# Spreading 1/rms by a repeated stationary column, and the normalised input made by VectorE alone, in small pieces

## The chip, the cores and the metric

The kernel runs as one launch on all 8 cores of one Trainium2 chip. Every core has its own share of the tokens (128 of the 1024 prompt tokens and 8 of the 64 sample tokens, 136 in all) and works on them to the end without talking to the others. The metric is the device time in microseconds of the slowest core. TensorE (PE in the profile) multiplies matrices, and PEld is its loading of the stationary operand. VectorE (DVE), ScalarE (ACT) and GpSimd (POOL) work element by element, and SyncE (SP) starts transfers.

## The reference

One step of a layer with three parts, each normalised before and after. `h = rms_norm(x, g)` multiplies each token by `1/sqrt(mean(x*x) + 1e-6)` and each feature by a gain.

1. Mix: an input projection of 1024 features, top-k sparse attention beside a gated spatial part, an output projection `w_o`, then `x = x + rms_norm(cat @ w_o, g_mix_post)`.
2. Memory attention: `q = rms_norm(x, g_mem_pre) @ w_mq` (4 heads of 128), softmax over 256 memory tokens, output projection `w_mo`, then `x = x + rms_norm(o @ w_mo, g_mem_post)`. The memory's own values are `rms_norm(mem, g_mem_kv) @ w_mv`.
3. Feed-forward: `x = x + rms_norm(square(relu(rms_norm(x, g_ffn_pre) @ w1)) @ w2, g_ffn_post)` with 4096 hidden features.

Everything is float32.

## The kernel before

**Layout.** All activations lie transposed: features on the 128 partitions, in `KD` = 8 blocks, tokens (`OWN` = 136) along the free dimension. One projection of 128 output features is 8 matmuls that add up in PSUM, each with a 128x128 block of weights as stationary operand and 128x136 of activations moving (`features`, line 1206). In the trace a float32 matmul is two records. Three outputs of 136 columns fit in a PSUM bank (`PER_BANK` = 3).

**Five norms.** The part around the change runs from the mix output (line 1465) to the end. It has five token norms: n_mix (of the mix output), n_mem (of x, ahead of memory attention), n_mo (of the memory output), n_ffn (of x, ahead of the feed-forward) and n_y (of the last output). Each (`TokenNorm`) goes through the same chain of steps, each on another engine and released by a semaphore:

- ScalarE squares (lines 885, 890), and VectorE adds the squares over the blocks (line 143). For n_mo and n_y it adds six blocks, and TensorE takes the other two itself.
- TensorE adds over the partitions (`pe_sums`, line 153): one column for the 128 prompt tokens, one for the last 128 of the 136 columns. So the sums lie with tokens on partitions.
- VectorE makes the mean (line 160), and GpSimd raises it to -1/2 (`pool_power`, line 165), into `rs`.
- VectorE multiplies the identity by `rs` into a diagonal, 128 and 8 columns (`dve_diag`, lines 170 and 171).
- TensorE multiplies a block of ones by this diagonal (`pe_spread`, line 176). That puts 1/rms of every token on all partitions, in bank 6.
- VectorE copies it to SBUF as `rb` (`dve_copy`, line 181).

**Folded norms.** A norm behind a part and the norm ahead of the next part overlap. The next part's input without its own 1/rms is `g_pre * (x + g_post * result * rb)`. GpSimd forms `xgp` = `g_pre * x` ahead of time (`gained`, line 664), and VectorE forms `ogg` = `result * g_post * g_pre` and `og` = `result * g_post` (lines 1088 and 1089). Once `rb` is there, `y_g = ogg * rb + xgp` is the input. VectorE does blocks 0 to 3 (`front`, lines 1097 and 1102: two products of two blocks each, then two additions), and GpSimd blocks 4 to 7 in the same way (`back`, lines 673 and 679). `residual` (lines 1109 and 1113) then brings x itself up to date on VectorE. The second norm's 1/rms is applied only to what comes out of the projection: to the queries (line 1125) and in the relu (line 1152).

**Order on TensorE.** Each engine's program is a fixed list. Between steps of the norms TensorE is given work that doesn't depend on them: the memory values (`memory_v`, line 1457, two outputs of 8 matmuls of 512 columns) around n_mix and n_mem, and filler matmuls without use (`keep_warm(2, 7)`, line 1168) around the spread of n_mo. The four query tiles and the up-projection's tiles are done one after another, 8 blocks each. In the first tile, TensorE waits before each block until `y_g` has it (`input_ready`, line 1475). Weights come in pairs of tiles of 1 MB, into slots that are freed by the matmuls that used them, from SyncE's queue.

**Order on GpSimd.** `gained` for n_mix waits for the last attention scores (line 682), runs, and is followed by the power and `back` of n_mix, the store of a part of the memory values, the power of n_mem, `gained` for n_mo (line 692, once x is up to date), the power and `back` of n_mo, and two more powers.

Of the kernel before, what the change touches and what calls it, by code (L numbers as in the profile page):

```python
# [20 lines left out]
ALU = mybir.AluOpType  # L21
# [4 lines left out]
P = 128  # L26
D = 1024
KD = D // P
SEQ, DEC, PAST = 1024, 64, 256
OWNP, OWNS = SEQ // NCORES, DEC // NCORES  # L30
# [92 lines left out]
class TokenNorm:  # L123
# [3 lines left out]

    NAMES = ("added", "sums", "mean", "power", "diag", "spread", "ready")

    def __init__(self, c, name, n, sems, squares, added):  # L130


        self.c, self.col, self.count, self.pieces, self.blocks = c, 2 * n, n + 1, squares, added
        self.squares = c.sem(f"{name}_squares")
        self.added, self.sums, self.mean, self.power, self.diag, self.spread, self.ready = sems
# [31 lines left out]
    def dve_diag(self, dve):  # L167
        c = self.c
        dve.wait_ge(self.power, self.count)
        dve.tensor_scalar(c.diag[:, 0:P], c.ident[:], c.rs[:, 0:1], None, ALU.mult)  # L170
        dve.tensor_scalar(c.diag[:, P:OWN], c.ident[:, P - OWNS:P], c.rs[:, 1:2], None, ALU.mult).then_inc(self.diag, 1)

    def pe_spread(self, pe):
        c = self.c
        pe.wait_ge(self.diag, self.count)
        pe.matmul(c.ps[:, 6, 0:OWN], c.ones[:], c.diag[:], start=True, stop=True).then_inc(self.spread, 1)
# [7 lines left out]
class Residual:  # L184

    NAMES = ("scaled", "kept", "front_t", "front", "back_t", "back", "added_t", "added")

    def __init__(self, n, sems):  # L190

        self.before, self.scaled_before = 2 * n, 2 * -(-KD // PER_BANK) * n
        self.scaled, self.kept, self.front_t, self.front, self.back_t, self.back, self.added_t, self.added = sems
# [11 lines left out]
def build_program(nc):  # L205
# [18 lines left out]
    with ExitStack() as stack:  # L224
# [9 lines left out]
        c.ms, c.rs, c.diag, c.rb, c.sq_sum = (  # L234
            m.put("ms", [P, 2]), m.put("rs", [P, 2]), m.put("diag", [P, OWN]), m.put("rb", [P, OWN]), m.put("sq_sum", [P, OWN]))
# [236 lines left out]
        with nc.Block() as block:  # L472
# [86 lines left out]
            def _(pool):  # L559
# [101 lines left out]
                def gained(gain, ready, count, r):  # L661

                    pool.wait_ge(ready, count)
                    pool.tensor_tensor(xgp[:], x[:], spread_gain(g[:, gain, :], 0, KD), ALU.mult).then_inc(r.kept, 2)

                def back(norm, r):

                    pool.wait_ge(norm.ready, norm.count)
                    for n in range(2):
                        s = slice(KD // 2 + 2 * n, KD // 2 + 2 * n + 2)  # L670
                        if n == 0:
                            pool.wait_ge(r.scaled, r.scaled_before + 2 * len(RESULT_BANKS))
                        pool.tensor_tensor(ogg[:, s, :], ogg[:, s, :], c.rb[:].unsqueeze(1).broadcast_to([P, 2, OWN]), ALU.mult).then_inc(r.back_t, 1)
                    for n in range(2):
                        s = slice(KD // 2 + 2 * n, KD // 2 + 2 * n + 2)
                        pool.wait_ge(r.back_t, r.before + n + 1)
                        if n == 0:
                            pool.wait_ge(r.kept, r.before + 2)
                        pool.tensor_tensor(y_g[:, s, :], ogg[:, s, :], xgp[:, s, :], ALU.add).then_inc(r.back, 1)


                pool.wait_ge(att_mm, HEADS)
                pool.wait_ge(s_mm, 1)
# [3 lines left out]
                back(n_mix, r_mix)  # L687
# [234 lines left out]
            def _(dve):  # L922
# [146 lines left out]
                def factors(norm):  # L1069
# [21 lines left out]
                def front(norm, r):  # L1091

                    dve.wait_ge(norm.ready, norm.count)
                    dve.wait_ge(r.scaled, r.scaled_before + 2 * len(RESULT_BANKS))
                    for n in range(2):
                        s = slice(2 * n, 2 * n + 2)
                        dve.tensor_tensor(ogg[:, s, :], ogg[:, s, :], spread(2), ALU.mult).then_inc(r.front_t, 1)
                    dve.wait_ge(r.kept, r.before + 2)
                    for n in range(2):
# [22 lines left out]
                dve.wait_ge(n_mem.ready, n_mem.count)  # L1122
# [23 lines left out]
                dve.wait_ge(n_ffn.ready, n_ffn.count)  # L1146
# [13 lines left out]
            def _(pe):  # L1160
# [45 lines left out]
                def features(t, src, out, o, size, ready=None):  # L1206
                    wait_tile(pe, t)
                    for n in range(KD):
                        if ready is not None:

                            input_ready(ready, n)
# [257 lines left out]
                memory_v(0, 3, 6)  # L1469
# [187 lines left out]
```

## Time and profile before

| | |
|---|---|
| median of 2 runs | 442.55 us (441.96 to 443.15) |
| profiled execution | 421.05 us |
| its span, slowest core | 419.3 us |
| spans of the 8 cores | 414.6 to 419.3 us |
| TensorE busy | 399.9 us (95%) |
| VectorE / ScalarE / GpSimd busy | 206.6 / 105.5 / 93.6 us |

The span runs from the first to the last instruction of a core; the time of the profiled execution includes what lies around it. Times in the rows are microseconds from the span's start, on the slowest core, unless they are marked ns. A line such as `PE L1212 MATMUL ps<-y_g,w` names engine, line of the kernel, operation, and output and inputs. `x64` is the number of records. In square brackets is the idle time of the engine ahead of the group, and what ended it.

### The profile page before, as it was taken

To read this page: it belongs to the slowest core of one execution; us is meant where nothing else is said; L and a number is where in the kernel's file an instruction comes from. 1 tells how busy PE (TensorE), PEld (TensorE's weight loads), DVE (VectorE), ACT (ScalarE), POOL (GpSimd) and SP (SyncE) were. 2 spreads that over 40 slices of the span, in tenths; PEclk is the share of its full clock that TensorE was granted. 3 is DMA by queue.
4 is the path that set the end of the run, shared out by engine and by line. 5 is a ranking of instruction groups with operands and counts; after the bars stand their busy time and mean duration, and the time that the engine had idled before them with its cause. 6 is when DMAs were issued, how large, how long until landed. Compare 5 with 4: busy or idle time off the path is not lost.

```text
span 419.3 us, 6433 instructions; the slowest of 8 cores (414.6 to 419.3 us)
## 1 busy us (share of the span) xinstructions
PE 399.9 (95%) x2752; PEld 347.3 (83%) x2752; DVE 206.6 (49%) x318; ACT 105.5 (25%) x190; POOL 93.6 (22%) x91
## 2 busy tenths in 40 slices
PE   6999999999999999999999988998999999999993
PEld 6999989576588889984698947698899999999992
DVE  1978111699999999965622276437310110000203
ACT  3755222743600362015530101410010110000000
POOL 1433128358199520010100042004000000000000
PEclk9899999999999999999999999989999999999997
DMA  7799051440531806993000842393289897879501
GB/s 185 258 289 313 7 188 58 162 105 0 202 100 40 274 1 220 290 359 119 2 2 2 238 165 62 125 300 124 100 301 299 266 294 258 289 259 329 216 0 55
DMA packets 19965, 71.84 MB, mean 171 GB/s; under 512 B 1984, under 2 KB 2640, under 8 KB 19936
## 3 DMA queue, kind: packets, MB, share of 16 engines
q1 hardware_dynamic: 19504, 70.33, 50.8%
q0 software_dynamic: 432, 1.10, 0.8%
q8 instruction: 22, 0.36, 0.4%
q14 instruction: 7, 0.06, 0.0%
HBM read 69.77 MB, written 1.65 MB: 170 GB/s over the span
## 4 chain that ended last, share of the span: by engine, by line
PE 51%; issue 38%; DVE 5%; POOL 2%; DMA 2%; ACT 1%; SPq 0%; DVEq 0%; POOLq 0%
PE ps L1297 11%; PE ps L1196 9%; PE ps L1212 9%; PE ps L1221 6%; PE ps L1378 2%; PE ps L1528 2%; DMA x_in<-x_t 2%; PE ps L1350 2%; PE ps L1263 1%; PE ps L1353 1%; PE ps L1388 1%; DVE sq_sum L143 1%; PE ps L1319 1%; DVE og L1109 1%; POOL rs L165 1%
## 5 line engine op out<-in xcount | busy, mean ns | idle before, releaser
L1212 PEld LDWEIGHTS ps<-y_g,w 128*128 128x128 f32 x384 | 44.9, 190 | 1.4 <-issue 1.0
L1212 PE MATMUL ps<-y_g,w 128*128 128x136 f32 x384 | 45.6, 279 | 0.4 <-DVE y_g L1102 0.2
L165 POOL TENSOR_TENSOR rs<-ms,neg_half 128x2 f32<-128x2 f32 x5 | 3.5, 704 | 185.8 <-DVE ms L160 185.8
L990 DVE MAX8 best<-work 128x8 f32<-128x1024 f32 x32 | 39.3, 1228 | 1.1
L992 DVE MATCH_REPLACE8 work<-best,work 128x1024 f32<-128x1024 f32 x32 | 38.7, 1208 | 0.0
L1556 PE MATMUL ps<-h_t,w 128*128 128x136 f32 x320 | 37.6, 279 | 0.0
L1556 PEld LDWEIGHTS ps<-h_t,w 128*128 128x128 f32 x320 | 37.3, 190 | 0.0
L1152 DVE SCALAR_TENSOR_TENSOR relu_h<-ps,rb 128x408 f32<-128x408 f32 (+1 forms) x11 | 6.2, 569 | 42.2 <-PE ps L1212 42.1
L885 ACT ACTIVATE sq<-ps 128x408 f32<-128x408 f32 (+1 forms) x9 | 4.3, 473 | 86.9 <-PE ps L1556 57.4
L1297 PE MATMUL ps<-w_hi,x_hi 128*128 128x512 f32 x64 | 25.3, 396 | 0.0
L1297 PE MATMUL ps<-w_lo,x_hi 128*128 128x512 f32 x64 | 25.2, 394 | 0.0
L1297 PE MATMUL ps<-w_hi,x_lo 128*128 128x512 f32 x64 | 25.2, 394 | 0.0
L1212 PE MATMUL ps<-y_g,w_more 128*128 128x136 f32 x192 | 23.3, 280 | 1.4 <-DVE y_g L1102 1.2
L1212 PEld LDWEIGHTS ps<-y_g,w_more 128*128 128x128 f32 x192 | 22.6, 190 | 1.7 <-issue 1.4
L1212 PE MATMUL ps<-h_own,w 128*128 128x136 f32 x192 | 22.8, 279 | 0.0
L1556 PE MATMUL ps<-h_t,w_more 128*128 128x136 f32 x192 | 22.7, 279 | 0.0
L1212 PEld LDWEIGHTS ps<-h_own,w 128*128 128x128 f32 x192 | 22.5, 190 | 0.1
L1556 PEld LDWEIGHTS ps<-h_t,w_more 128*128 128x128 f32 x192 | 22.5, 190 | 0.0
L143 DVE TENSOR_REDUCE sq_sum<-sq 128x136 f32<-128x1088 f32 (+1 forms) x5 | 9.6, 1915 | 25.8 <-ACT sq L885 23.5
L1089 DVE TENSOR_TENSOR og<-ps,gains_sb 128x408 f32<-128x408 f32 (+1 forms) x9 | 4.7, 527 | 34.9 <-ACT sq L885 34.9
L918 ACT ACTIVATE h_t<-relu_h 128x408 f32<-128x408 f32 (+1 forms) x11 | 5.8, 533 | 52.0 <-DVE relu_h L1152 52.0
L571 POOL TENSOR_TENSOR w_lo<-w,w_hi 128x1024 fp32r<-128x1024 f32 x6 | 14.3, 2397 | 14.1 <-ACT w_hi L706 14.0
(257 smaller groups left out, 753.5 us busy)
## 6 DMA issues: line engine op xcount, KB each, us to landing
w<-w_tiles SPq DMA_DIRECT2D x39, 1024.0 KB, 7.6
w_more<-w_tiles SPq DMA_DIRECT2D x16, 1024.0 KB, 6.5
x_in<-x_t SPq DMA_DIRECT2D x5, 740.0 KB, 8.7
x_in_w<-x_t SPq DMA_DIRECT2D x2, 740.0 KB, 9.2
m_in<-m_t SPq DMA_DIRECT2D x2, 512.0 KB, 6.4
x<-x_own SPq DMA_DIRECT2D x1, 544.0 KB, 14.4
o_y<-x SPq DMA_DIRECT2D x2, 272.0 KB, 2.2
work<-adm SPq DMA_DIRECT2D x1, 512.0 KB, 6.3
```

What stands on the lines that cost most here:

```text
L143: dve.tensor_reduce(out=c.sq_sum[:], in_=c.sq[:, 0:self.blocks, :].rearrange("p k n -> p n k"), axis=AX.X, op=ALU.add).then_inc(self.added, 1)
L571: pool.tensor_tensor(w_lo[s][:], tile(SPLIT[n]), w_hi[s][:].bitcast(F32), ALU.subtract).then_inc(lo_done, 1)
L990: dve.max(out=best[:], in_=work[:]).then_inc(topped, 1)
L992: dve.match_replace(out=work[:], in_to_replace=best[:], in_values=work[:], imm_value=TAKEN).then_inc(topped, 1)
L1196: last = pe.matmul(ps[:, b, first:first + size], wp[:, n, j * P:(j + 1) * P], xp[:, n, o:o + size], start=(n == 0 and i == 0 and first == ...
L1212: last = pe.matmul(out, tile(t)[:, n * P:(n + 1) * P], src[:, n, o:o + size], start=(n == 0), stop=(n == KD - 1))
L1221: last = pe.matmul(out_of(b)[:, 0:size], wp[SPLIT_SLOT[n]][:, kb * P:(kb + 1) * P], xp[:, kb, o:o + size], start=(kb == 0 and i == 0), sto ...
L1297: last = pe.matmul(ps[:, chunk_bank(first + j), :], xp[:, kb, DEC + j * P:DEC + (j + 1) * P], wp[s][:, cols], start=(kb == 0 and i == 0), ...
L1350: last = pe.matmul(ps[:, chunk_bank(chunk_at("zv", 0)), :], xp[:, kb, X_OWN:ALL - OWNS], wp[s][:], start=(kb == 0 and i == 0), stop=(kb == ...
L1378: done = pe.matmul(ps[:, 2 * (1 - e) + b, :], q[r, p, 0:OWNP], k[r, p, b * 512:(b + 1) * 512], start=True, stop=True)
L1528: last = pe.matmul(ps[:, b, s], tile(t)[:, o:o + P], om[:, kb, :], start=(kb == 0), stop=(kb == MH - 1))
L1556: last = pe.matmul(ps[:, b, s], tile(t)[:, kb * P:(kb + 1) * P], h_t[:, f, :], start=(f == 0), stop=(f == NF - 1))
```

## The change

- The diagonal goes. TensorE takes the column `rs` itself as stationary operand, repeated 128 times by an access pattern of stride zero, and the identity as moving operand. That takes two matmuls, one of 128 columns and one of 8, as there are two columns in `rs`.
- VectorE reads the result from PSUM (`fresh`) in the normalisation and the residual. The copy to `rb` stays for n_mem and n_ffn alone.
- `back` goes. VectorE normalises all eight blocks, in pieces of 1, 1, 2, 2 and 2 blocks, a piece's product always ahead of the addition of the piece before.
- TensorE takes the four query tiles, and the first three tiles of the up-projection, block by block: block 0 of all tiles, then block 1, waiting ahead of each piece (`features_by_block`).
- Memory values are distributed anew: four matmuls instead of three ahead of the sums of n_mix, one and one instead of two between sums and spread, one instead of three behind the spread, one more behind the queries.
- On GpSimd, `gained` for n_mix waits for the attention result and the gating (`cat_done`, `gate_done`), and `gained` for n_mo for the softmax of memory attention (`mem_norm`). Both come later than before.

```diff
--- before.py
+++ after.py
@@ -164,16 +164,11 @@
         pool.wait_ge(self.mean, self.count)
         pool.tensor_tensor(c.rs[:], c.ms[:], c.neg_half[:, 0:2], ALU.pow).then_inc(self.power, 1)
 
-    def dve_diag(self, dve):
-        c = self.c
-        dve.wait_ge(self.power, self.count)
-        dve.tensor_scalar(c.diag[:, 0:P], c.ident[:], c.rs[:, 0:1], None, ALU.mult)
-        dve.tensor_scalar(c.diag[:, P:OWN], c.ident[:, P - OWNS:P], c.rs[:, 1:2], None, ALU.mult).then_inc(self.diag, 1)
-
     def pe_spread(self, pe):
         c = self.c
-        pe.wait_ge(self.diag, self.count)
-        pe.matmul(c.ps[:, 6, 0:OWN], c.ones[:], c.diag[:], start=True, stop=True).then_inc(self.spread, 1)
+        pe.wait_ge(self.power, self.count)
+        pe.matmul(c.ps[:, 6, 0:P], c.rs[:, 0:1].broadcast_to([P, P]), c.ident[:], start=True, stop=True)
+        pe.matmul(c.ps[:, 6, P:OWN], c.rs[:, 1:2].broadcast_to([P, P]), c.ident[:, P - OWNS:P], start=True, stop=True).then_inc(self.spread, 1)
 
     def dve_copy(self, dve):
         c = self.c
@@ -185,12 +180,14 @@
-    NAMES = ("scaled", "kept", "front_t", "front", "back_t", "back", "added_t", "added")
+    NAMES = ("scaled", "kept", "front_t", "front", "added_t", "added")
+    PIECES = ((0, 1), (1, 2), (2, 4), (4, 6), (6, 8))
     def __init__(self, n, sems):
-        self.before, self.scaled_before = 2 * n, 2 * -(-KD // PER_BANK) * n
-        self.scaled, self.kept, self.front_t, self.front, self.back_t, self.back, self.added_t, self.added = sems
+        self.before, self.scaled_before, self.front_before = 2 * n, 2 * -(-KD // PER_BANK) * n, len(self.PIECES) * n
+        self.kept_count = n + 1
+        self.scaled, self.kept, self.front_t, self.front, self.added_t, self.added = sems
 class Core:
@@ -661,37 +657,19 @@
                 def gained(gain, ready, count, r):
 
                     pool.wait_ge(ready, count)
-                    pool.tensor_tensor(xgp[:], x[:], spread_gain(g[:, gain, :], 0, KD), ALU.mult).then_inc(r.kept, 2)
-
-                def back(norm, r):
-
-                    pool.wait_ge(norm.ready, norm.count)
-                    for n in range(2):
-                        s = slice(KD // 2 + 2 * n, KD // 2 + 2 * n + 2)
-                        if n == 0:
-                            pool.wait_ge(r.scaled, r.scaled_before + 2 * len(RESULT_BANKS))
-                        pool.tensor_tensor(ogg[:, s, :], ogg[:, s, :], c.rb[:].unsqueeze(1).broadcast_to([P, 2, OWN]), ALU.mult).then_inc(r.back_t, 1)
...
-                        pool.tensor_tensor(y_g[:, s, :], ogg[:, s, :], xgp[:, s, :], ALU.add).then_inc(r.back, 1)
-
-
-                pool.wait_ge(att_mm, HEADS)
-                pool.wait_ge(s_mm, 1)
+                    pool.tensor_tensor(xgp[:], x[:], spread_gain(g[:, gain, :], 0, KD), ALU.mult).then_inc(r.kept, 1)
+
+                pool.wait_ge(cat_done, 1)
+                pool.wait_ge(gate_done, 2)
                 pool.wait_ge(stored, 16 * (NSTORES - 1))
                 gained(G_MEM_PRE, x_own_in, 16, r_mix)
                 n_mix.pool_power(pool)
-                back(n_mix, r_mix)
                 pool.wait_ge(mv_out, 1)
                 pool.dma_start(o_mv, mv[0:OWNM, 0, :]).then_inc(stored, 16)
                 n_mem.pool_power(pool)
-                pool.wait_ge(r_mix.back, r_mix.before + 2)
+                pool.wait_ge(mem_norm, MH + 1)
                 gained(G_FFN_PRE, r_mix.added, r_mix.before + 2, r_mo)
                 n_mo.pool_power(pool)
-                back(n_mo, r_mo)
                 n_ffn.pool_power(pool)
                 n_y.pool_power(pool)
                 pool.wait_ge(stored, 16 * NSTORES)
@@ -1071,11 +1049,15 @@
-                    norm.dve_diag(dve)
-                    norm.dve_copy(dve)
+                    if norm.pieces == 1:
+                        norm.dve_copy(dve)
+
+                def fresh(n):
+
+                    return ps[:, 6, 0:OWN].unsqueeze(1).broadcast_to([P, n, OWN])
@@ -1090,23 +1072,31 @@
                 def front(norm, r):
-                    dve.wait_ge(norm.ready, norm.count)
                     dve.wait_ge(r.scaled, r.scaled_before + 2 * len(RESULT_BANKS))
-                    for n in range(2):
-                        s = slice(2 * n, 2 * n + 2)
-                        dve.tensor_tensor(ogg[:, s, :], ogg[:, s, :], spread(2), ALU.mult).then_inc(r.front_t, 1)
-                    dve.wait_ge(r.kept, r.before + 2)
-                    for n in range(2):
-                        s = slice(2 * n, 2 * n + 2)
-                        dve.wait_ge(r.front_t, r.before + n + 1)
-                        dve.tensor_tensor(y_g[:, s, :], ogg[:, s, :], xgp[:, s, :], ALU.add).then_inc(r.front, 1)
+                    dve.wait_ge(r.kept, r.kept_count)
+                    dve.wait_ge(norm.spread, norm.count)
+                    def times(n):
+                        a, b = r.PIECES[n]
+                        dve.tensor_tensor(ogg[:, a:b, :], ogg[:, a:b, :], fresh(b - a), ALU.mult).then_inc(r.front_t, 1)
+                    def plus(n):
+                        a, b = r.PIECES[n]
+                        dve.wait_ge(r.front_t, r.front_before + n + 1)
+                        dve.tensor_tensor(y_g[:, a:b, :], ogg[:, a:b, :], xgp[:, a:b, :], ALU.add).then_inc(r.front, 1)
+                    times(0)
+                    for n in range(1, len(r.PIECES)):
+                        times(n)
+                        plus(n - 1)
+                    plus(len(r.PIECES) - 1)
                 def residual(norm, r):
-                    dve.wait_ge(norm.ready, norm.count)
+                    dve.wait_ge(norm.spread, norm.count)
                     for n in range(2):
                         s = slice(n * KD // 2, (n + 1) * KD // 2)
-                        dve.tensor_tensor(og[:, s, :], og[:, s, :], spread(KD // 2), ALU.mult).then_inc(r.added_t, 1)
+                        dve.tensor_tensor(og[:, s, :], og[:, s, :], fresh(KD // 2), ALU.mult).then_inc(r.added_t, 1)
                     for n in range(2):
                         s = slice(n * KD // 2, (n + 1) * KD // 2)
                         dve.wait_ge(r.added_t, r.before + n + 1)
@@ -1466,23 +1453,30 @@
                     b, s = own_slot((2, 3, 4), n)
                     features(T_WO + n, cat, ps[:, b, s], 0, OWN).then_inc(wo_mm, 1)
-                memory_v(0, 3, 6)
+                memory_v(0, 3, 7)
                 n_mix.pe_sums(pe)
-                memory_v(0, 6, KD).then_inc(mv_mm, 1)
+                memory_v(0, 7, KD).then_inc(mv_mm, 1)
+                memory_v(1, 0, 1)
                 n_mix.pe_spread(pe)
-                memory_v(1, 0, 3)
-                def input_ready(r, kb):
-                    pe.wait_ge(r.front if kb < KD // 2 else r.back, r.before + kb % (KD // 2) // 2 + 1)
-                for n in range(MH):
-                    b, s = own_slot((1, 3), n)
-                    last = features(T_MQ + n, y_g, ps[:, b, s], 0, OWN, ready=r_mix if n == 0 else None)
-                last.then_inc(mq_mm, 1)
+                memory_v(1, 1, 2)
+                def features_by_block(r, t, slots):
+                    for n in range(len(slots)):
+                        wait_tile(pe, t + n)
+                    for kb in range(KD):
+                        ready = [a for a, b in r.PIECES]
+                        if kb in ready:
+                            pe.wait_ge(r.front, r.front_before + ready.index(kb) + 1)
+                        for n, (b, s) in enumerate(slots):
+                            last = pe.matmul(ps[:, b, s], tile(t + n)[:, kb * P:(kb + 1) * P], y_g[:, kb, :], start=(kb == 0 and s.start == 0), stop=(kb == KD - 1), skip_group_check=True)
+                    return last
+                features_by_block(r_mix, T_MQ, [own_slot((1, 3), n) for n in range(MH)]).then_inc(mq_mm, 1)
+                memory_v(1, 2, 3)
                 n_mem.pe_sums(pe)
-                memory_v(1, 3, 4).then_inc(mv_mm, 1)
-                memory_v(1, 4, 5)
+                memory_v(1, 3, 5).then_inc(mv_mm, 1)
                 n_mem.pe_spread(pe)
                 memory_v(1, 5, 6)
                 pe.wait_ge(mq_done, 2)
@@ -1537,8 +1531,10 @@
                     size = min(PER_BANK, NF - n * PER_BANK)
                     if n >= 3:
                         pe.wait_ge(up_relu, n - 2)
-                    for i in range(size):
-                        last = features(T_W1 + n * PER_BANK + i, y_g, ps[:, (2, 4, 7)[n % 3], i * OWN:(i + 1) * OWN], 0, OWN, ready=r_mo if n + i == 0 else None)
+                    if n == 0:
+                        last = features_by_block(r_mo, T_W1, [own_slot((2,), i) for i in range(PER_BANK)])
+                    for i in range(size if n else 0):
+                        last = features(T_W1 + n * PER_BANK + i, y_g, ps[:, (2, 4, 7)[n % 3], i * OWN:(i + 1) * OWN], 0, OWN)
                     last.then_inc(up_mm, 1)
                     if n == 0:
                         n_ffn.pe_sums(pe)
```

## Rows read from the trace of the kernel before

**Rows 1.** The page, busy us, share of the span, instructions.

```profile
PE 399.9 (95%) x2752; PEld 347.3 (83%) x2752; DVE 206.6 (49%) x318; ACT 105.5 (25%) x190; POOL 93.6 (22%) x91
```

**Rows 2.** Timeline, first norm: start, length (us), engine, line, operation, [idle before].

```profile
240.66 2.74 PE L1457 MATMUL ps<-w_more,h_m 128*128 128x512 f32 x6
...
244.14 0.61 PE L153 MATMUL ps<-ones,sq_sum 128*128 128x1 f32 x4 [0.74 <-DVE sq_sum L143]
...
246.41 0.40 PE L176 MATMUL ps<-diag,ones 128*128 128x136 f32 x2
...
246.84 0.30 DVE L181 COPY rb<-ps 128x136 f32<-128x136 f32 x1 [0.64 <-PE ps L176]
...
248.46 1.92 DVE L1102 TENSOR_TENSOR y_g<-ogg,xgp 128x272 f32<-128x272 f32 x2
...
249.60 8.04 PE L1212 MATMUL ps<-y_g,w 128*128 128x136 f32 x64 [0.23 <-DVE y_g L1102]
```

**Rows 3.** Timeline, residual and second norm.

```profile
250.29 1.91 DVE L1109 TENSOR_TENSOR og<-og,rb 128x544 f32<-128x544 f32 x2
...
254.65 2.13 DVE L143 TENSOR_REDUCE sq_sum<-sq 128x136 f32<-128x1088 f32 x1 [1.18 <-ACT sq L890]
...
257.48 0.50 PE L153 MATMUL ps<-ones,sq_sum 128*128 128x1 f32 x4
...
258.27 0.72 POOL L165 TENSOR_TENSOR rs<-ms,neg_half 128x2 f32<-128x2 f32 x1 [6.74 <-DVE ms L160]
...
258.97 1.99 POOL L664 TENSOR_TENSOR xgp<-x,gains_sb 128x1088 f32<-128x1088 f32 x1
...
259.02 2.03 DVE L170 TENSOR_SCALAR diag<-ident,rs 128x128 f32<-128x128 f32 x1 [0.84 <-POOL rs L165]
...
261.25 0.50 PE L176 MATMUL ps<-diag,ones 128*128 128x136 f32 x2 [1.44 <-DVE diag L171]
...
262.96 1.99 PE L1493 MATMUL ps<-mk,q_m 128*128 128x256 f32 x8 [0.36 <-DVE q_m L1125]
```

**Rows 4.** Timeline, third norm, first bank of the up-projection, fourth norm.

```profile
283.96 1.81 PE L1168 MATMUL ps<-ident,ones 128*128 128x128 f32 x14
...
285.60 0.48 PE L176 MATMUL ps<-diag,ones 128*128 128x136 f32 x2
...
288.88 6.19 PE L1212 MATMUL ps<-y_g,w_more 128*128 128x136 f32 x48 [1.24 <-DVE y_g L1102]
...
296.10 0.61 PE L153 MATMUL ps<-ones,sq_sum 128*128 128x1 f32 x4 [1.03 <-DVE sq_sum L143]
```

**Rows 5.** Timeline, last norm and final products.

```profile
411.92 0.70 POOL L165 TENSOR_TENSOR rs<-ms,neg_half 128x2 f32<-128x2 f32 x1 [114.24 <-DVE ms L160]
...
413.13 0.50 PE L176 MATMUL ps<-diag,ones 128*128 128x136 f32 x2 [1.49 <-DVE diag L171]
...
414.07 1.36 DVE L1109 TENSOR_TENSOR og<-og,rb 128x544 f32<-128x544 f32 x2
```

**Rows 6.** Tile rb: shortest/median/longest ns, first and last start, forms.

```profile
L1109 DVE TENSOR_TENSOR og<-og,rb x6: 712/722/1277, 250.3 to 414.7; 128x544 f32<-128x544 f32 x6
...
L1097 DVE TENSOR_TENSOR ogg<-ogg,rb x4: 442/722/1003, 247.2 to 286.8; 128x272 f32<-128x272 f32 x4
...
L1125 DVE TENSOR_TENSOR q_m<-ps,rb x2: 290/436/583, 262.1 to 262.6; 128x408 f32<-128x408 f32 x1, 128x136 f32<-128x136 f32 x1
```

**Rows 7.** Line 1450, a repeated column as stationary operand.

```profile
L1450 PEld LDWEIGHTS ps<-ident,rc x16: 132/137/137, 220.3 to 221.1; 128*64 128x64 f32 x16
```

**Rows 8.** Stretches: busy us of PE, PEld, DVE, ACT, POOL; granted clock, DMA share.

```profile
272.00:276.00 4.00, 3.71 (x23) 3.62 (x23) 0.00 (x0) 0.20 (x1) 0.00 (x0) 0.74 1.05 324
...
276.00:280.00 4.00, 4.00 (x30) 4.00 (x30) 1.07 (x2) 0.51 (x1) 0.00 (x0) 0.84 0.90 318
...
288.00:292.00 4.00, 3.00 (x23) 2.83 (x24) 4.00 (x5) 0.00 (x0) 2.27 (x3) 1.00 0.02 4
...
320.00:360.00 40.00, 40.00 (x347) 40.00 (x347) 3.36 (x6) 3.63 (x7) 0.00 (x0) 1.00 0.85 276
```

More of the change, by code:

```diff
@@ L123 @@
 class TokenNorm:
-    NAMES = ("added", "sums", "mean", "power", "diag", "spread", "ready")
+    NAMES = ("added", "sums", "mean", "power", "spread", "ready")
     def __init__(self, c, name, n, sems, squares, added):
-        self.c, self.col, self.count, self.pieces, self.blocks = c, 2 * n, n + 1, squares, added
+        self.c, self.col, self.count, self.pieces, self.blocks, self.copies = c, 2 * n, n + 1, squares, added, (n + 1) // 2
         self.squares = c.sem(f"{name}_squares")
-        self.added, self.sums, self.mean, self.power, self.diag, self.spread, self.ready = sems
+        self.added, self.sums, self.mean, self.power, self.spread, self.ready = sems
     def dve_add(self, dve):
@@ L233, in build_program @@
         neg_half = c.neg_half = m.put("neg_half", [P, 16])
-        c.ms, c.rs, c.diag, c.rb, c.sq_sum = (
-            m.put("ms", [P, 2]), m.put("rs", [P, 2]), m.put("diag", [P, OWN]), m.put("rb", [P, OWN]), m.put("sq_sum", [P, OWN]))
+        c.ms, c.rs, c.rb, c.sq_sum = m.put("ms", [P, 2]), m.put("rs", [P, 2]), m.put("rb", [P, OWN]), m.put("sq_sum", [P, OWN])
         g = m.put("gains_sb", [P, 7, KD])
@@ L663, in gained @@
                     pool.wait_ge(ready, count)
-                    pool.tensor_tensor(xgp[:], x[:], spread_gain(g[:, gain, :], 0, KD), ALU.mult).then_inc(r.kept, 2)
-                def back(norm, r):
-                    pool.wait_ge(norm.ready, norm.count)
-                    for n in range(2):
-                        s = slice(KD // 2 + 2 * n, KD // 2 + 2 * n + 2)
-                        if n == 0:
-                            pool.wait_ge(r.scaled, r.scaled_before + 2 * len(RESULT_BANKS))
-                        pool.tensor_tensor(ogg[:, s, :], ogg[:, s, :], c.rb[:].unsqueeze(1).broadcast_to([P, 2, OWN]), ALU.mult).then_inc(r.back_t, 1)
-                    for n in range(2):
[L675 to L678, printed above, removed]
-                        pool.tensor_tensor(y_g[:, s, :], ogg[:, s, :], xgp[:, s, :], ALU.add).then_inc(r.back, 1)
-                pool.wait_ge(att_mm, HEADS)
-                pool.wait_ge(s_mm, 1)
+                    pool.tensor_tensor(xgp[:], x[:], spread_gain(g[:, gain, :], 0, KD), ALU.mult).then_inc(r.kept, 1)
+                pool.wait_ge(cat_done, 1)
+                pool.wait_ge(gate_done, 2)
                 pool.wait_ge(stored, 16 * (NSTORES - 1))
@@ L1121, in _ @@
                 factors(n_mem)
-                dve.wait_ge(n_mem.ready, n_mem.count)
+                dve.wait_ge(n_mem.ready, n_mem.copies)
                 dve.wait_ge(mq_mm, 1)
@@ L1145, in _ @@
                 factors(n_ffn)
-                dve.wait_ge(n_ffn.ready, n_ffn.count)
+                dve.wait_ge(n_ffn.ready, n_ffn.copies)
                 for n in range(-(-NF // PER_BANK)):
@@ L1204, in _, with features @@
                 last.then_inc(start_mm, 1)
-                def features(t, src, out, o, size, ready=None):
+                def features(t, src, out, o, size):
                     wait_tile(pe, t)
                     for n in range(KD):
-                        if ready is not None:
-                            input_ready(ready, n)
                         last = pe.matmul(out, tile(t)[:, n * P:(n + 1) * P], src[:, n, o:o + size], start=(n == 0), stop=(n == KD - 1))
```

1 line of the change is left out of this document (removed).

## The prediction

> **What bounds the kernel now.** I read the page first: TensorE is busy for 399.9 us of the span of 419.3 [rows 1]. So nearly the whole time is TensorE's own work, which the change leaves as it is but for five small matmuls. It can win only where TensorE stands still, and I therefore went on to the timeline of the stretches in which one of the five token norms runs, TensorE and VectorE side by side. Four places show TensorE waiting for a norm.
>
> In the first, behind the mix output, three memory matmuls (2.74 us) start at 240.66 while VectorE sums the squares. They run out 0.74 us too early, and the sums start at 244.14. From there a chain of short steps on three engines follows: power on GpSimd, spread matmul, a copy, two products, two additions. Only at 249.60 can the first query matmul begin [rows 2].
>
> The second is the worst. GpSimd starts its 128x1088 product at 258.97, and VectorE's diagonal, issued at 259.02, takes 2.03 us. TensorE has 1.44 us with nothing to do before the spread at 261.25, and 0.36 more before the scores at 262.96 [rows 3].
>
> In the third, behind the memory output, filler matmuls keep TensorE occupied on either side of the spread at 285.60. It waits 1.24 us for the first input piece at 288.88, and after the first up-projection bank 1.03 us for the next norm's sums at 296.10 [rows 4]. The fourth is the end, where nothing hides anything: 1.49 us before the spread at 413.13, and 0.94 from there to the final product at 414.07 [rows 5].
>
> The timeline also shows what GpSimd does to VectorE. Products of 272 take between 442 and 1003 ns, those of 544 between 712 and 1277 [rows 6]. By the timeline the long ones lie beside GpSimd's half, and so do the additions, 1.92 us for two of 272 [rows 2]. The change takes GpSimd out of these stretches.
>
> **The price of a VectorE piece.** From 442 ns at 272 and 712 at 544, one element costs 0.99 ns and a piece 172 ns besides. The two products of 544 at the end take 1.36 us and not twice 0.712 [rows 5, 6], so consecutive pieces overlap by 0.07. A piece thus adds 0.24 us at 136 and 0.37 at 272. The new operand comes from PSUM. The nearest row, the query scaling out of PSUM, has 290 ns at 136 and 582 at 408 [rows 6]: no dearer than SBUF. I take PSUM as free. The Trainium skill, "VectorE: DVE Perf Modes", section on the TRN2 errata, speaks against such pieces: a fixed 58 cycles from SBUF but 120 from PSUM, and operands of 512 or more are advised. My estimate by that page would be 0.3 us more per normalisation; the PSUM rows here do not show the difference.
>
> The new order is four pieces of 136 and six of 272: 4 x 0.24 + 6 x 0.37 + 0.07 = 3.2 us for all eight blocks, from the spread on. Before, copy, products and additions took 3.5 us for half of them (246.84 to 250.38) and GpSimd as long for the rest. The first piece is now ready three pieces after the start: 0.24 + 0.24 + 0.31 = 0.8 us, against 2.7 (246.84 to about 249.5).
>
> **The spread.** Its one matmul becomes two, each of two records. At 8.04 us for 64 records [rows 2] two more records cost 0.25. A repeated column as stationary operand has one relative: 64 wide it loads in 137 ns [rows 7], which is no sign of a slow load. I take no penalty; bounds 0 to 0.2 us each. The two diagonal pieces disappear from VectorE: at the end of the kernel 0.5 us lie between power and spread (412.62 to 413.13 [rows 5]).
>
> **First norm.** Four memory matmuls at 0.9 end at 244.25, so the sums start about when they did. With 0.5 for them and two more memory matmuls, the spread comes at 246.55, no earlier than now: the diagonal that has gone was already covered by memory matmuls. VectorE starts 0.68 later (0.43 as before, from 246.41 to 246.84, and 0.25), at 247.23, and the first piece is there at 248.03. TensorE has by then done one more memory matmul (246.55, 0.5 for the spread, 0.9). It starts the queries at about 248.05 instead of 249.60, with one memory matmul less behind it. A matmul of this kind takes 0.23 to 0.24 us (347 records in 40 us, two to a matmul [rows 8]). In block order TensorE needs a new block each 0.95 us, and VectorE delivers one per 0.45 or less, so no stall is left. The 32 matmuls then take about 7.6 us, to 255.65, and the postponed memory matmul lasts to 256.55.
>
> **Second norm.** VectorE ends the normalisation at 250.4, about when it does now. From the residual's start at 250.29 to the end of its sum of squares at 256.78 are 6.49 us, of which 0.56 is the one product that GpSimd held up (1277 against 712 ns) [rows 3, 6]. So the squares are summed by 256.3, just under TensorE's 256.55 against 257.48 now. The sums, two memory matmuls and the spread follow at 258.85 in place of 261.25, since nothing now lies between power and spread. The power is ready at 258.1, by the present distance (257.48 to the power's end at 258.99). After 0.25 for the longer spread, the scores start 2.2 us earlier, at 260.8. The displaced 128x1088 product now runs behind the softmax, beside no VectorE piece of a norm, and is needed only behind the spread at 285.60.
>
> **Third and fourth norm.** The fillers (1.81 us at 283.96) are kept, and now it is they that hold the spread: it stays at 285.60. The first piece is there at 287.1, the second fillers end at 287.8, and the up-projection starts about 1.1 us earlier than 288.88. This is not kept. Its first bank is done at 293.5, and then TensorE must wait for the fourth norm's sums of squares. VectorE starts at 286.3, ends at 289.5, and has the squares summed 6.49 less 0.56 later, as in the second norm: at 295.4. So the sums move from 296.10 to 295.4: 0.7 us won, and the wait ahead of them grows from 1.03 to 1.9. Block order is worth almost nothing here. The bounds are 0 (the chain is no shorter) and 1.1.
>
> **Last norm.** Without diagonal and copy, 0.45 and 0.4 us go, and the second spread matmul costs 0.25 to 0.4 at the low clock there: 0.5 won.
>
> **Sum.** 2.2 + 0.7 + 0.5 = 3.4 us. GpSimd's first product, moved behind the gating, costs nothing: VectorE has its own inputs from TensorE to wait for there, and the product is needed only behind the first norm's spread. Weights cost nothing either: the DMA engines are all but idle (share 0.02) where the up-projection begins [rows 8], so nothing is outstanding for a start 1 us earlier. The profiled execution has 421.05 us, 1.75 around its span; the change would make it 417.65. The median shown, 442.55, is 21.5 above it, which the trace doesn't explain; I carry the ratio over, 0.992, which gives **439.0**.
>
> **Rivals.** First, the clock. TensorE was granted 0.74 and 0.84 in two stretches of 4 us in the memory output, a mean of its levels 2.4 and 1.2 GHz: 1.04 and 0.64, 1.7 us lost, behind the stretch of many waits [rows 8]. With the waits closed, this fall may not come: 415.95, or 437.2. As well the longer wait of 1.9 us ahead of the up-projection may bring a fall into dense matmuls: 419.35, or 440.8. For the first speaks that the engine is fuller by 2.2 us, for the second that the new wait is as long as any before it.
>
> Second, less wait than in the profile. If the runs' longer time is TensorE's, its memory matmuls cover the chains for longer, and about half of the gain is left: 1.7 us, 419.35, again 440.8.
>
> Third, slower. The additions of 272 take 0.96 us each (1.92 for two). I put that on GpSimd; if it is the price of two SBUF sources, eight blocks of additions cost about 2.1 us more per normalisation. The scores then gain only 0.3, the fourth norm's sums come 1.4 late, and the end gains 0.5: 421.65, or 443.2. It decides from some 1.8 us per normalisation on. Against it stands the uncontended 712 ns of 544 with two SBUF sources.
>
> Fourth, the change does not do what it says: the spread waits for the power all the same, and fillers or memory matmuls stand before it. That is in the sum for the first and third norm.
>
> **How the numbers follow.** Forecast 42%, clock fall avoided 17%, new clock fall 13%, half the gain 12%, slower but within 2% 5%. None reaches 8.9 us, which is 2% and about what a measurement tells from no change. I leave 7% beyond that on the fast side and 4% on the slow one, as the step from profile to runs is unexplained. With half of the runs' spread (1.2 us) at either end and the open bounds of the spread matmuls the range is 435.5 to 441.9. Within 2%: 0.89.
>
> **What would show it.** Right: no long VectorE piece beside GpSimd from the mix output on; additions of 272 near 0.44 us; the wait before the second spread gone; scores about 2.2 us after their present distance is cut; the fourth norm's wait grown towards 1.9 us. Wrong: products from PSUM far above 0.3 and 0.44 us, query matmuls in block order slower than 0.24 us, a spread loaded slowly, or a low clock in the up-projection.

## The result, and the profile after

The changed kernel is slightly faster: its time is 0.9913 of the time before, 95% interval 0.988 to 0.9946, against a forecast of 0.992. The medians of all executions are 437.72 us (12, changed) and 442.93 (11, before). Most executions of both kernels are longer than the rest by some 20 us and more, with some cores at a lower clock for long stretches: the medians contain them, which is the 21.5 us that the prediction could not explain, while the ratio and the two profiles of this section leave them out. The profiled execution has 416.55 us (421.05 before), with spans of 410.1 to 414.8 us on the cores.

The page, busy time of the engines (compare [rows 1]):

```profile
PE 399.4 (96%) x2762; PEld 348.3 (84%) x2762; DVE 200.3 (48%) x317; ACT 105.6 (25%) x190; POOL 86.5 (21%) x83
```

TensorE has ten records more and nearly the same busy time (399.4 us against 399.9). What shrank is its idle time, from 19.4 to 15.4 us of the span, and that is found in the timeline. First and second norm (compare [rows 2, 3]):

```profile
240.45 3.60 PE L1444 MATMUL ps<-w_more,h_m 128*128 128x512 f32 x8
...
243.95 0.61 PE L153 MATMUL ps<-ones,sq_sum 128*128 128x1 f32 x4
...
246.21 0.38 PE L170 MATMUL ps<-ident,rs 128*128 128x128 f32 x2
...
246.43 0.29 PE L171 MATMUL ps<-ident,rs 128*128 128x8 f32 x2
...
246.86 0.50 DVE L1081 TENSOR_TENSOR ogg<-ogg,ps 128x136 f32<-128x136 f32 x2 [2.11 <-PE ps L171]
247.28 0.29 DVE L1086 TENSOR_TENSOR y_g<-ogg,xgp 128x136 f32<-128x136 f32 x1
...
247.71 7.65 PE L1473 MATMUL ps<-y_g,w 128*128 128x136 f32 x64
...
249.09 0.78 DVE L1086 TENSOR_TENSOR y_g<-ogg,xgp 128x272 f32<-128x272 f32 x2
249.80 1.34 DVE L1099 TENSOR_TENSOR og<-og,ps 128x544 f32<-128x544 f32 x2
...
256.06 0.50 PE L153 MATMUL ps<-ones,sq_sum 128*128 128x1 f32 x4
...
258.22 0.38 PE L170 MATMUL ps<-ident,rs 128*128 128x128 f32 x2
...
259.94 1.99 PE L1487 MATMUL ps<-mk,q_m 128*128 128x256 f32 x8 [0.25 <-DVE q_m L1115]
```

From the first sums to the first query matmul there are now 3.76 us instead of 5.46, to the scores (the first matmul of the memory attention, `ps<-mk,q_m`) 15.99 instead of 18.82. The only idle time named on these TensorE lines is 0.25 us; the two additions of 272 that took 1.92 us take 0.78. In the kernel before, three memory matmuls stood between the first spread and the queries:

```profile
246.64 2.74 PE L1457 MATMUL ps<-w_more,h_m 128*128 128x512 f32 x6
```

They ended at 249.38, 0.22 us ahead of the queries. A faster normalisation alone, with the old order on TensorE, could therefore have brought the queries forward by a few tenths of a microsecond at most; the faster pieces and the memory matmuls taken out of this place win together. Third and fourth norm (compare [rows 4]), then the last (compare [rows 5]):

```profile
280.93 1.81 PE L1158 MATMUL ps<-ident,ones 128*128 128x128 f32 x14
...
282.58 0.39 PE L170 MATMUL ps<-ident,rs 128*128 128x128 f32 x2
...
283.23 0.50 DVE L1081 TENSOR_TENSOR ogg<-ogg,ps 128x136 f32<-128x136 f32 x2 [1.96 <-PE ps L171]
...
284.59 5.72 PE L1473 MATMUL ps<-y_g,w_more 128*128 128x136 f32 x48
...
285.46 0.79 DVE L1086 TENSOR_TENSOR y_g<-ogg,xgp 128x272 f32<-128x272 f32 x2
...
292.11 0.61 PE L153 MATMUL ps<-ones,sq_sum 128*128 128x1 f32 x4 [1.79 <-DVE sq_sum L143]
...
408.13 0.69 POOL L165 TENSOR_TENSOR rs<-ms,neg_half 128x2 f32<-128x2 f32 x1 [114.45 <-DVE ms L160]
408.88 0.30 PEld L170 LDWEIGHTS ps<-ident,rs 128*128 128x128 f32 x2 [1.10 <-POOL rs L165]
...
409.60 1.35 DVE L1099 TENSOR_TENSOR og<-og,ps 128x544 f32<-128x544 f32 x2 [1.54 <-PE ps L171]
```

The up-projection starts 1.27 us closer to the third spread (2.01 against 3.28), but the wait ahead of the fourth norm's sums has grown from 1.03 to 1.79 us, and the sums come only 0.97 closer.

### The profile page after: what moved, and what is told of

The parts are those of the page before. It is cut to its first block, busy times and chain, and to the rows that moved or that the text cites. A ratio compares the mean times of both kernels' runs of the same rounds, so it can differ in the third digit from the quotient of the medians.

```text
span 414.8 us, 6440 instructions; the slowest of 8 cores (410.1 to 414.8 us)
## 1 busy us (share of the span) xinstructions
PE 399.4 (96%) x2762; PEld 348.3 (84%) x2762; DVE 200.3 (48%) x317; ACT 105.6 (25%) x190; POOL 86.5 (21%) x83
## 3 DMA queue, kind: packets, MB, share of 16 engines
HBM read 69.77 MB, written 1.65 MB: 172 GB/s over the span
## 4 chain that ended last, share of the span: by engine, by line
PE 64%; issue 28%; DVE 4%; DMA 2%; ACT 1%; POOL 0%; SPq 0%; DVEq 0%; POOLq 0%
PE ps L1199 12%; PE ps L1284 11%; PE ps L1186 9%; PE ps L1208 6%; PE ps L1444 3%; PE ps L1365 2%; PE ps L1473 2%; PE ps L1522 2%; PE ps L1384 2%; PE ps L1375 2%; DMA x_in<-x_t 2%; PE ps L1337 2%; PE ps L1250 1%; PE ps L1340 1%; DVE sq_sum L143 1%
## 5 line engine op out<-in xcount | busy, mean ns | idle before, releaser
L1199 PE MATMUL ps<-y_g,w 128*128 128x136 f32 x320 | 37.8, 279 | 0.0
L1199 PEld LDWEIGHTS ps<-y_g,w 128*128 128x128 f32 x320 | 37.4, 190 | 0.0
L1199 PE MATMUL ps<-y_g,w_more 128*128 128x136 f32 x144 | 17.3, 280 | 0.0
L1199 PEld LDWEIGHTS ps<-y_g,w_more 128*128 128x128 f32 x144 | 16.9, 190 | 0.0
```

Source lines behind the costliest of these rows:

```text
L1199: last = pe.matmul(out, tile(t)[:, n * P:(n + 1) * P], src[:, n, o:o + size], start=(n == 0), stop=(n == KD - 1))
```

## The experiments

Stretches between two events on one core repeat to 0.02 us from core to core wherever the clock is full, so they tell more than whole times. The table gives them in us, from cores at full clock in that stretch: from the first norm's sums to the first query matmul, the second sums and the scores; from the third spread to the up-projection and the fourth sums; from the fourth sums to the last norm's sums; from those to the end of the last addition. A dash: no core at full clock there. The last column is an exception: no core has the full clock at the end (0.67 to 0.96), and the shortest core is given. There the kernel before has 6.77 to 7.09 us over its cores, the changed one 6.06 to 6.07.

| kernel | queries | second sums | scores | up-proj. | fourth sums | to last sums | end |
|---|---|---|---|---|---|---|---|
| before | 5.46 | 13.34 | 18.82 | 3.28 | 10.50 | 113.84 | 6.77 |
| after | 3.77 | 12.12 | 16.00 | 2.01 | 9.53 | 114.05 | 6.06 |
| product moved only | 5.45 | 13.33 | 17.11 | 3.27 | 10.50 | - | 6.77 |
| column only (second run) | 5.57 | 13.45 | 17.33 | 3.30 | 10.52 | 114.05 | 6.41 |
| after, product not moved | 3.77 | 12.12 | 16.00 | 2.01 | 9.53 | - | 6.06 |
| after, tiles in order | 3.77 | 12.12 | 16.00 | 2.01 | 9.54 | - | 6.06 |
| after, queries in order | 3.77 | 13.08 | 16.97 | 2.01 | 9.53 | 114.05 | 6.06 |
| after, four pieces | 4.19 | 12.54 | 16.43 | 2.01 | 9.40 | 114.05 | 6.06 |
| after, copied | 4.11 | 12.46 | 16.35 | 2.01 | 9.89 | 114.05 | 6.40 |
| after, sums later | 3.77 | 12.12 | 16.00 | 2.01 | 9.57 | 112.20 | 6.06 |
| after, later and fewer fillers | 3.77 | 12.12 | 16.00 | 1.61 | 10.95 | 110.24 | 6.06 |

**What held up the second norm.** The kernel before, with GpSimd's second product moved:

```diff
-                pool.wait_ge(r_mix.back, r_mix.before + 2)
+                pool.wait_ge(mem_norm, MH + 1)
```

> The kernel before, with one edit: GpSimd's 128x1088 product for n_mo waits for the softmax of the memory attention instead of its own last addition. Theory: the second norm's wait is the collision of this product with VectorE's diagonal (2.03 us instead of 0.29). Without the collision TensorE's two memory matmuls set the second spread: from the first norm's sums to the scores 17.15 us instead of 18.82, and nothing else moves (queries after 5.46 us, fourth norm's sums 10.50 after the third spread). Rival, the gain comes from VectorE's new normalisation: 18.8 as before.

Measured 17.11 us on the four cores at full clock; no other stretch that can be read changed. Timeline of one core of this kernel:

```profile
261.24 0.28 DVE L170 TENSOR_SCALAR diag<-ident,rs 128x128 f32<-128x128 f32 x1 [0.84 <-POOL rs L165]
...
261.86 0.40 PE L176 MATMUL ps<-diag,ones 128*128 128x136 f32 x2
...
263.47 1.99 PE L1493 MATMUL ps<-mk,q_m 128*128 128x256 f32 x8 [0.36 <-DVE q_m L1125]
```

The diagonal takes 0.28 us where it took 2.03 [rows 3]. One moved wait gives 1.71 of the 2.82 us that the change wins on this stretch. Then the other half alone, the kernel before with the column spread:

```diff
-        pe.wait_ge(self.diag, self.count)
-        pe.matmul(c.ps[:, 6, 0:OWN], c.ones[:], c.diag[:], start=True, stop=True).then_inc(self.spread, 1)
+        pe.wait_ge(self.power, self.count)
+        pe.matmul(c.ps[:, 6, 0:P], c.rs[:, 0:1].broadcast_to([P, P]), c.ident[:], start=True, stop=True)
+        pe.matmul(c.ps[:, 6, P:OWN], c.rs[:, 1:2].broadcast_to([P, P]), c.ident[:, P - OWNS:P], start=True, stop=True).then_inc(self.spread, 1)
...
-                    norm.dve_diag(dve)
```

> The kernel before, with the spread by a repeated column of rs and no diagonal; copy, GpSimd's half, order of TensorE and GpSimd as before. Theory: removing the diagonal is worth the same 1.65 us as moving the product, not 1.65 more, since it only takes away the victim of the same collision: first norm's sums to scores 17.2 us. Last norm 0.35 us shorter. The second spread matmul costs 0.2 where nothing else is won: queries 5.65 instead of 5.46, fourth norm's sums 10.7 instead of 10.50. Rival: the product then holds up VectorE's copy or query scaling instead, and sums to scores stays above 18.4.

The first run gave 17.9 to 18.5 us, for the most part between the two theories, but there even a pair of memory matmuls in the stretch was slow on every core (2.2 to 2.4 us against 1.96). A second run of the same kernel separated the clock from the question:

> The kernel before, with the spread by a repeated column and no diagonal, a second time: in the first run the clock was low in the stretch in question on every core. Theory: beside GpSimd's product the copy takes 0.30 us and the query scaling 0.79 as without it, so at full clock sums to scores is 17.2 to 17.4 us (18.82 before). Rival: it stays above 18 at full clock as well, so the product holds up something else.

It gave 17.33 to 17.34 us on all eight cores, and the product beside copy and query scaling:

```profile
255.81 1.99 POOL L665 TENSOR_TENSOR xgp<-x,gains_sb 128x1088 f32<-128x1088 f32 x1
256.48 0.38 PE L176 MATMUL ps<-ident,rs 128*128 128x128 f32 x2
256.70 0.29 PE L177 MATMUL ps<-ident,rs 128*128 128x8 f32 x2
...
257.02 0.30 DVE L182 COPY rb<-ps 128x136 f32<-128x136 f32 x1 [2.01 <-PE ps L177]
257.36 0.79 DVE L1125 TENSOR_TENSOR q_m<-ps,rb 128x408 f32<-128x408 f32 x2
```

So the collision needs both, product and diagonal, and either edit removes it. The column alone wins 1.49 us and the moved product 1.71; the difference of 0.22 is the second spread matmul, 0.11 at the queries and 0.11 more behind the second spread. Two sizes of the expectation were wrong: this matmul costs the queries 0.11 us and not 0.2, and the fourth sums 0.02. The product can then return to its old place in the changed kernel:

```diff
-                pool.wait_ge(mem_norm, MH + 1)
+                pool.wait_ge(r_mix.front, r_mix.front_before + len(r_mix.PIECES))
```

> The changed kernel, with GpSimd's product for n_mo back where it was, right behind the second norm's power (it waits for VectorE's last addition of the normalisation). Theory: no diagonal is left to collide with; copy and query scaling take an operand from PSUM and run beside the product as fast as without it. Sums to scores 16.0 us as in the changed kernel, so moving the product is worth nothing in this company. Rival: the collision returns with the copy or the query scaling, 17 us or more.

16.00 us on the two cores at full clock, to the hundredth the changed kernel's. Moving the product has no effect once the diagonal is gone. The Trainium skill, "SBUF — State Buffer", section "SBUF: two separate sides", lets GpSimd and VectorE share one pair of SBUF ports, which one instruction holds to its end; on VectorE's side it names operations in a two-port mode or with two SBUF inputs. These runs agree: the diagonal (2.03 against 0.28 us) and the additions with two SBUF inputs (0.96 against 0.43) suffer, copy and query scaling with a PSUM input do not. The runs show the collision; that a port is the reason, no run here shows.

**Block order.** The changed kernel, with the up-projection's first tiles in order:

```diff
-                        last = features_by_block(r_mo, T_W1, [own_slot((2,), i) for i in range(PER_BANK)])
+                        for i in range(PER_BANK):
+                            b, s = own_slot((2,), i)
+                            last = features_by_block(r_mo, T_W1 + i, [(b, s)])
```

> The changed kernel, with the first three tiles of the up-projection one after another again instead of block by block; the queries stay block by block. Theory, as forecast: block order is worth nothing there, since the fourth norm's sums wait for VectorE: the up-projection starts 2.0 us and the fourth sums 9.53 us after the third spread, and the rest of the kernel follows unchanged (114.05 us to the last norm's sums). Rival: stalls in the first tile push the bank past VectorE's sums, 9.8 us or more.

```profile
285.46 6.26 PE L1473 MATMUL ps<-y_g,w_more 128*128 128x136 f32 x48
292.99 0.61 PE L153 MATMUL ps<-ones,sq_sum 128*128 128x1 f32 x4 [1.27 <-DVE sq_sum L143]
```

The bank takes 0.54 us longer (6.26 against 5.72), and the wait behind it is 0.52 shorter: fourth sums at 9.54 us. What followed the fourth sums lay under a low clock on all cores and can't be compared. The same edit at the queries:

```diff
-                features_by_block(r_mix, T_MQ, [own_slot((1, 3), n) for n in range(MH)]).then_inc(mq_mm, 1)
+                for n in range(MH):
+                    last = features_by_block(r_mix, T_MQ + n, [own_slot((1, 3), n)])
+                last.then_inc(mq_mm, 1)
```

> The changed kernel, with the four query tiles one after another instead of block by block. Theory: here block order is worth something, unlike in the up-projection, because TensorE and not VectorE sets what follows. The first tile follows the pieces (one per 0.6 us and more, against 0.24 us a matmul) and ends 0.75 us late; second sums 12.85 us after the first instead of 12.12, scores 16.7 instead of 16.0, fourth sums unchanged at 9.53. Rival: the tile order costs under 0.2 us, as in the up-projection.

```profile
246.35 0.97 PE L1473 MATMUL ps<-y_g,w 128*128 128x136 f32 x4
247.52 7.45 PE L1473 MATMUL ps<-y_g,w 128*128 128x136 f32 x60 [0.20 <-DVE y_g L1086]
```

The query matmuls take 8.62 us from the first to the last instead of 7.65, as the first tile has to wait for the pieces. Scores after 16.97 us, 0.97 later: the same order is worth nothing ahead of a wait for VectorE, and 0.97 us where TensorE sets the pace. The expectation, 0.7 us, was 0.27 short.

**Pieces and PSUM.**

```diff
-    PIECES = ((0, 1), (1, 2), (2, 4), (4, 6), (6, 8))
+    PIECES = ((0, 2), (2, 4), (4, 6), (6, 8))
```

> The changed kernel, with four pieces of two blocks instead of 1, 1, 2, 2, 2. Theory, by 0.24 us a piece of 136 and 0.37 of 272: the first piece comes 0.4 us later, queries 4.2 us after the first sums instead of 3.77 (scores 16.4); but the eight pieces end 0.2 us earlier, so the fourth sums come 9.33 us after the third spread instead of 9.53, and the up-projection still starts at 2.0. Rival, the fixed part of a piece is hidden: fourth sums stay at 9.53.

Queries 4.19 us and scores 16.43 as expected. The fourth sums come 0.13 us earlier and not 0.2, so two extra pieces cost 0.13. The small pieces win 0.43 us in the first norm and lose the 0.13 in the fourth. Then the copy put back, so that products and residual read SBUF (edit shortened to its core):

```diff
-                    if norm.pieces == 1:
-                        norm.dve_copy(dve)
+                    norm.dve_copy(dve)
...
-                    return ps[:, 6, 0:OWN].unsqueeze(1).broadcast_to([P, n, OWN])
+                    return spread(n)
```

> The changed kernel, with the copy of the spread into SBUF back ahead of every norm's use; products and residual read the copy. Theory: reading PSUM is free, so what the copy costs is its 0.30 us and a hand-over: queries 4.1 us after the first sums (3.77 in the changed kernel), up-projection 2.0 after the third spread as now, since the fillers cover it, fourth sums 9.87 (9.53), end 6.4 us after the last norm's sums (6.06). Rival, a PSUM operand costs some 0.06 us a piece: the copy gives 0.3 us per normalisation back, and fourth sums stay at 9.53.

All four stretches came out within 0.03. The product's line, shortest, median and longest ns, in the changed kernel (136 and 272 elements out of PSUM):

```profile
L1081 DVE TENSOR_TENSOR ogg<-ogg,ps x10: 287/428/429, 246.9 to 285.1; 128x272 f32<-128x272 f32 x6, 128x136 f32<-128x136 f32 x4
```

and in the kernel with the copy, where it reads SBUF:

```profile
L1080 DVE TENSOR_TENSOR ogg<-ogg,rb x10: 293/434/436, 247.1 to 285.7; 128x272 f32<-128x272 f32 x6, 128x136 f32<-128x136 f32 x4
```

PSUM is not dearer but 6 ns cheaper a piece, and the copy costs what its length and its hand-over cost: 0.34 us at the queries, 0.36 at the fourth sums.

**The wait that the change leaves.** The fourth norm's sums one tile later:

```diff
                         last = features(T_W1 + n * PER_BANK + i, y_g, ps[:, (2, 4, 7)[n % 3], i * OWN:(i + 1) * OWN], 0, OWN)
+                        if (n, i) == (1, 0):
+                            n_ffn.pe_sums(pe)
                     last.then_inc(up_mm, 1)
-                    if n == 0:
-                        n_ffn.pe_sums(pe)
```

> The changed kernel, with the fourth norm's sums taken by TensorE behind the fourth tile of the up-projection instead of behind the third. Theory: the wait of 1.79 us ahead of these sums is idle time of TensorE that the tile's 1.9 us fill, and the fourth spread has time enough: third spread to the last norm's sums 121.8 us instead of 123.6, time 0.4% below the changed kernel, ratio to the kernel before about 0.987. Rival: the later sums hold up the relu or the clock falls, and third spread to last sums stays above 123.

9.57 + 112.20 = 121.77 us from the third spread to the last sums, 123.58 in the changed kernel. Ratio to the kernel before 0.9871 (0.9855 to 0.9887).

```profile
285.63 5.73 PE L1473 MATMUL ps<-y_g,w_more 128*128 128x136 f32 x48
291.19 2.02 PE L1199 MATMUL ps<-y_g,w_more 128*128 128x136 f32 x16
293.18 0.61 PE L153 MATMUL ps<-ones,sq_sum 128*128 128x1 f32 x4
```

The sums now follow without idle time. Last, the sums behind the fifth tile, `(n, i) == (1, 1)`, and

```diff
-                keep_warm(2, WARM_NORM)
+                keep_warm(2, 4)
```

at both places:

> The changed kernel, with the fourth norm's sums behind the fifth tile, and 4 filler matmuls instead of 7 on either side of the third spread. Theory: the first fillers hold the spread, which comes 1.2 us after they begin instead of 1.64 (then the power sets it); the up-projection starts 1.5 us behind it instead of 2.0, as the first piece of input is there after 1.4. With the wait gone, third fillers to the last norm's sums falls from 125.2 to about 122.5 us; ratio to the kernel before about 0.984. Rival: fewer fillers let the clock fall in the up-projection, at some 1.7 us.

```profile
281.20 1.14 PE L1158 MATMUL ps<-ident,ones 128*128 128x128 f32 x8
...
282.36 0.49 PE L170 MATMUL ps<-ident,rs 128*128 128x128 f32 x2
...
283.97 5.80 PE L1473 MATMUL ps<-y_g,w_more 128*128 128x136 f32 x48
```

From the third fillers to the last sums 122.35 us (1.16 + 10.95 + 110.24) instead of 125.22. The ratio is 0.9837 (0.9814 to 0.9859), better than the changed kernel's 0.9913: sums moved and fillers cut take off nearly as much again as the whole change. Of the 1.06 us beyond the run before, 0.88 lie ahead of the up-projection, where the fillers were cut (1.16 + 1.61 instead of 1.64 + 2.01; 1.2 + 1.5 was expected). The rival, a fall of the clock in the up-projection, came on none of the eight cores.

## Why the prediction was right, and which steps were not

- **The place of the gain**: right. 2.82 us of it lie between first sums and scores (forecast 2.2), 0.97 between third spread and fourth sums (0.7), 0.71 at the end (0.5). Of the 0.71, half is the diagonal and half the copy: 6.77 us before, 6.41 with the diagonal alone gone, 6.40 in the changed kernel with the copy put back, 6.06 without it.
- **The second norm** was mis-sized. By the forecast the scores come 16.55 us behind the first sums (260.8 less 244.25), and they come at 16.00. The largest term is the longer spread, put at 0.25 us: the scores follow it by 1.72 us instead of 1.71. Its second matmul does cost 0.11 there, as with the product moved and one spread matmul the scores follow by 1.61; but before, the spread came out of 1.44 us of idle time and was 0.10 slower itself (0.50 us long against 0.40). Sums to second spread were put at 2.30 us and take 2.16, the query matmuls at 7.6 and take 7.49. Why the wait vanished was right: the collision, shown from both sides.
- **The first norm**: right. By the forecast the queries start 3.80 us behind the first sums (248.05 less 244.25), and they start at 3.77, 1.69 earlier than before. Reading PSUM in place of the copy is worth 0.34 of it and the small first pieces 0.42; the second spread matmul takes 0.11 back. No run separates the rest, GpSimd's half that went and the memory matmuls that were moved.
- **Pieces**: 3.2 us were forecast for a normalisation; 283.23 to 286.25 at the third norm are 3.02, as a piece adds 0.21 us at 136 and 0.35 at 272 instead of 0.24 and 0.37. That is most of what the fourth sums come earlier than forecast. PSUM as free: right. By an estimate from the figures of the Trainium skill ("VectorE: DVE Perf Modes", section on the TRN2 errata) the copied kernel should have won 0.3 us back. Its pieces took 6 ns more each and it won nothing; here the measurement decides.
- **Third and fourth norm**: right, fillers hold the spread (1.64 before and after), the earlier start is not kept, the wait grows (1.79; forecast 1.9), and block order is worth nothing there. The first spread, too, comes no earlier, as forecast: 2.26 us behind the first sums, 2.27 before.
- **A step that failed**: the fourth norm's spread has two matmuls as well, in the middle of dense up-projection, with no wait to hide in. From fourth to last sums that costs 0.21 us (113.84 to 114.05), and the kernel with the column alone has the same 114.05. The sum left it out.
- **The sum**: 2.82 + 0.97 + 0.71 - 0.21 = 4.29 us; the profiled executions differ by 4.5, the ratio says 3.7 (2.3 to 5.1) of 421.05, the forecast said 3.4. That 0.992 lies so close to 0.9913 is in part luck: all three gains were put too low, one cost was left out, and the stretches add up to a quarter more than the forecast. The interval holds both.
- **The rivals.** The additions at 0.96 us are out (0.43). Half of the gain, 1.7 us, is out as well, as it lies below the interval of 2.3 to 5.1. The fall of the clock was not avoided. Before, the memory output took 9.35 instead of 7.68 us on two of eight cores, and on four others the memory attention lost 1.65 us; after, the memory output does on five, here one of them and one that was spared:

```profile
269.77 9.35 PE L1522 MATMUL ps<-om,w 128*128 128x136 f32 x64 [0.29 <-ACT om L890]
...
267.01 7.68 PE L1522 MATMUL ps<-om,w 128*128 128x136 f32 x64 [0.29 <-ACT om L890]
```

In the other kernels a fall of this size between scores and third sums came on none to six of the eight cores, so its number says nothing of the change. The new fall in the up-projection is real, but on one core of eight. Its stretches (length, busy us of PE, PEld, DVE, ACT and POOL, granted clock, DMA share, GB/s):

```profile
286.00:290.00 4.00, 2.32 (x15) 2.33 (x16) 1.78 (x2) 0.00 (x0) 0.69 (x1) 0.86 0.76 232
290.00:294.00 4.00, 4.00 (x27) 4.00 (x26) 0.00 (x0) 0.00 (x0) 0.00 (x0) 0.71 0.07 30
```

TensorE was idle for 1.79 us ahead of the fourth sums at 287.68; then dense matmuls follow, and the granted clock of the second stretch, 0.71, is a mean of 2.4 and 1.2 GHz. This core takes 115.72 us to the last sums instead of 114.05.

## What to carry to other kernels

When an instruction takes several times its usual length, look for the one that runs beside it on GpSimd: here removing either was enough, so don't add up both gains. Ahead of a wait for VectorE, finer order on TensorE bought nothing; put independent work in front of the wait instead, as the moved sums did. Count an added instruction at every call, the ones in dense stretches first.

## What the runs showed of the hardware

A VectorE product read its small operand from PSUM in 287 and 428 ns (136 and 272 elements), from SBUF in 293 and 434. A stationary operand made of one repeated column loads in 190 ns:

```profile
L170 PEld LDWEIGHTS ps<-ident,rs x10: 185/190/192, 245.8 to 409.0; 128*128 128x128 f32 x10
```

So does a full block of weights (`y_g,w`, line 1199: mean 190 ns).

The clock behind the wait ahead of the fourth sums fell on 1 of 8 cores after 1.79 us of waiting (changed kernel), on 2 of 8 after 1.66 (four pieces), on 4 of 8 after 2.16 (copied), on 1 of the 6 readable cores of the kernel with the queries in order (1.79), on none of 8 after 1.03 (before), and on none of the 16 cores of the two kernels without that wait. Where it fell, it cost 1.67 us. So removing the wait seems to spare these cores this much more. No run varied the wait alone, and the counts are small: it isn't shown.
